# State phase: transposes of inputs and decayed keys moved from TensorE to DMA, every fourth weight cast moved from GpSimd to VectorE

### What does this kernel compute?

```python
u = rmsnorm(h, norm_g)
proj = u @ w_in                       # q, k, v, gate, g_low
log_a = log_sigmoid(g_low @ w_gate2 + b_gate) / 16
# recurrence over the positions, per head:
new_state = exp(b_last) * state + einsum('bhsd,bhsv->bhdv', k * exp(b_last - b), v)
```

### Which lines change?

The input blocks are transposed by `dma_start_transpose` from `xnp` straight into `uTp`, and the decayed keys from `kdT` into `kdn`; the TensorE transposes and the VectorE copies out of PSUM go. SyncE issues these transposes from its in-order queue, each between the loads of its step. Of the 56 weight chunks every fourth (14) is cast by VectorE, one step later in the list than its load; the other 42 stay on GpSimd.

```diff
+    def w_cast(n):
+        if n < 0:
+            return w_pool(-1)
+        return w_vec(n // 4) if n % 4 == 3 else w_pool(3 * (n // 4) + n % 4)
+    behind = 1 if NQ >= 28 else 0
+    casts_at = [*w_now, ()]
...
         def _(sp):
+                elif st[0] == "xT":
+                    b = st[1]
+                    sp.wait_ge(*p["xn"](b))
+                    sp.wait_ge(*p_uT[b % 4](b // 4 - 1))
+                    sp.wait_ge(*p["kT"](4 * (b // 4 - 2) + 3))
+                    sp.dma_start_transpose(out=uTp[b // 4 % 2][:, :, (b % 4) * 128:(b % 4 + 1) * 128],
+                                           in_=xnp[b % NXN][:, :]).then_inc(p_uT[b % 4].sem, 16)
+                elif st[0] == "ktr":
+                    q = st[1]
+                    nb = width(q // 4) // 128
+                    sp.wait_ge(*p["kdT"](q))
+                    sp.wait_ge(*p["G"](q - 2, 1))
+                    sp.dma_start_transpose(out=kdn[q % 2][:, 0:nb, :],
+                                           in_=kdT[q % 2][:, 0:nb * 128]).then_inc(p_kdn[q % 2].sem, 16)
...
         def _(pe):
-                if op == "xT":
-                    pe.wait_ge(*p["xn"](q))
-                    pe.wait_ge(*t_free(st))
-                    for k in range(8):
-                        last = pe.transpose(out=bkb(t_bank(st))[:, k * 128:(k + 1) * 128],
-                                            in_=xnp[q % NXN][:, k * 128:(k + 1) * 128], identity=ident[:, :])
-                    last.then_inc(p["xT"].sem, 1)
...
-                    pe.wait_ge(*p["uT"](min(4 * q + 3, NPRE - 1)))
+                    for b in range(4 * q, min(4 * q + 4, NPRE)):
+                        pe.wait_ge(*p_uT[b % 4](b // 4))
...
-                elif op == "ktr":
-                    pe.wait_ge(*p["kdT"](q))
-                    pe.wait_ge(*t_free(st))
-                    for c in range(width(pp) // 128):
-                        last = pe.transpose(out=bkb(t_bank(st))[:, c * 128:(c + 1) * 128],
-                                            in_=kdT[q % 2][:, c * 128:(c + 1) * 128], identity=ident[:, :])
-                    last.then_inc(p["ktr"].sem, 1)
...
-                    pe.wait_ge(*p["kdn"](q))
+                    pe.wait_ge(*p_kdn[q % 2](q // 2))
...
         def _(dve):
-                if op == "xT":
-                    dve.wait_ge(*p["xT"](q))
-                    dve.wait_ge(*p["kT"](4 * (pp - 2) + 3))
-                    dve.tensor_copy(out=uTp[pp % 2][:, :, (q % 4) * 128:(q % 4 + 1) * 128],
-                                    in_=bkb(t_bank(st)).rearrange("p (k t) -> p k t", k=8)).then_inc(p["uT"].sem, 1)
+                if op == "w" or (st == ("gt", 0) and behind):
+                    for n in [i for i in casts_at[q - behind if op == "w" else NQ - 1] if i % 4 == 3]:
+                        _, dst, w, g = rest[n]
+                        dve.wait_ge(*w_rest[n % 4](n // 4))
+                        dve.tensor_scalar(out=dst, in0=wst[n % 4][:, 0:w], scalar1=g, scalar2=None,
+                                          op0=ALU.mult).then_inc(w_vec.sem, 1)
...
-                elif op == "ktr":
-                    nb = width(pp) // 128
-                    dve.wait_ge(*p["ktr"](q))
-                    dve.wait_ge(*p["G"](q - 2, 1))
-                    dve.tensor_copy(out=kdn[q % 2][:, 0:nb, :],
-                                    in_=bkb(t_bank(st))[:, 0:nb * 128].rearrange("p (c t) -> p c t", c=nb)).then_inc(p["kdn"].sem, 1)
...
         def _(pool):
-                    for n in w_now[st[1]]:
+                    for n in [i for i in w_now[st[1]] if i % 4 != 3]:
```

More of the change, by code:

```diff
@@ L182, in build_program @@
     p = {}
-    for name in ("sq", "rrl", "rr", "xn", "xT", "uT", "gl", "glT", "z", "ze", "zl", "c", "nce", "ee", "dec",
-                 "kT", "kdT", "ktr", "kdn", "gb", "gt", "gts", "s", "ss", "sb"):
+    for name in ("sq", "rrl", "rr", "xn", "gl", "glT", "z", "ze", "zl", "c", "nce", "ee", "dec",
+                 "kT", "kdT", "gb", "gt", "gts", "s", "ss", "sb"):
         p[name] = Signal(nc, "p_" + name)
@@ L187, in build_program @@
     p["Ga"] = Signal(nc, "p_Ga", 2)
+    p_uT = [Signal(nc, f"p_uT{i}", unit=16) for i in range(4)]
+    p_kdn = [Signal(nc, f"p_kdn{i}", unit=16) for i in range(2)]
     p_x = [Signal(nc, f"p_x{i}", unit=16) for i in range(4)]
@@ L192, in build_program @@
     w_rest = [Signal(nc, f"w_rest{i}", unit=16) for i in range(4)]
-    w_cast = Signal(nc, "w_cast")
+    w_pool = Signal(nc, "w_pool")
+    w_vec = Signal(nc, "w_vec")
     def chunks_k():
@@ L295, in build_program @@
                 ("gt", 2), ("s", 1), ("gb", 3), ("gt", 3), ("s", 2), ("s", 3)]
-    t_uses = [st for st in order_p if st[0] in ("xT", "ktr", "gt")]
+    t_uses = [st for st in order_p if st[0] == "gt"]
     def t_bank(st):
@@ L304, in t_free @@
         if u < 0:
-            return p["uT"](-1)
-        return p[{"xT": "uT", "ktr": "kdn", "gt": "gts"}[t_uses[u][0]]](t_uses[u][1])
+            return p["gts"](-1)
+        return p["gts"](t_uses[u][1])
     with nc.Block() as block:
@@ L321, in _ @@
             sp.wait_ge(*w_cast(len(rest) - 1))
+            sp.wait_ge(*w_cast(len(rest) - 2))
         @block.tensor
@@ L327, in _ @@
                 pp, h = q // 4, q % 4
-                if op == "xT":
-                    pe.wait_ge(*p["xn"](q))
-                    pe.wait_ge(*t_free(st))
-                    for k in range(8):
-                        last = pe.transpose(out=bkb(t_bank(st))[:, k * 128:(k + 1) * 128],
-                                            in_=xnp[q % NXN][:, k * 128:(k + 1) * 128], identity=ident[:, :])
-                    last.then_inc(p["xT"].sem, 1)
-                elif op == "gl":
+                if op == "gl":
                     w = width(q)
-                    pe.wait_ge(*p["uT"](min(4 * q + 3, NPRE - 1)))
+                    for b in range(4 * q, min(4 * q + 4, NPRE)):
+                        pe.wait_ge(*p_uT[b % 4](b // 4))
                     pe.wait_ge(*p["kdT"](4 * q - 2))
@@ L384, in _ @@
                     pe.wait_ge(*w_cast(len(rest) - 1))
+                    pe.wait_ge(*w_cast(len(rest) - 2))
                     pe.wait_ge(*p["ss"](q - 2))
@@ L448, in _ @@
                 pp, h = q // 4, q % 4
-                if op == "xT":
-                    dve.wait_ge(*p["xT"](q))
-                    dve.wait_ge(*p["kT"](4 * (pp - 2) + 3))
-                    dve.tensor_copy(out=uTp[pp % 2][:, :, (q % 4) * 128:(q % 4 + 1) * 128],
-                                    in_=bkb(t_bank(st)).rearrange("p (k t) -> p k t", k=8)).then_inc(p["uT"].sem, 1)
-                elif op == "z":
+                if op == "w" or (st == ("gt", 0) and behind):
[4 more added lines that the diff above has]
+                                          op0=ALU.mult).then_inc(w_vec.sem, 1)
+                if op == "z":
                     w = width(pp)
@@ L467, in _ @@
                     dve.wait_ge(*p["ee"](q))
-                    dve.wait_ge(*p["ktr"](q - 2))
+                    dve.wait_ge(*p_kdn[q % 2](q // 2 - 1))
                     dve.tensor_tensor(out=kdT[q % 2][:, 0:w], in0=bk[(P_K0, P_K1)[q % 2]][:, 0:w], in1=ee[q % 2][:, 0:w],
                                       op=ALU.mult).then_inc(p["kdT"].sem, 1)
-                elif op == "ktr":
-                    nb = width(pp) // 128
-                    dve.wait_ge(*p["ktr"](q))
-                    dve.wait_ge(*p["G"](q - 2, 1))
-                    dve.tensor_copy(out=kdn[q % 2][:, 0:nb, :],
-                                    in_=bkb(t_bank(st))[:, 0:nb * 128].rearrange("p (c t) -> p c t", c=nb)).then_inc(p["kdn"].sem, 1)
                 elif op == "G":
@@ L503, in _ @@
                         pool.tensor_scalar(out=dst, in0=wst[n % 4][:, 0:w], scalar1=g, scalar2=None,
-                                           op0=ALU.mult).then_inc(w_cast.sem, 1)
+                                           op0=ALU.mult).then_inc(w_pool.sem, 1)
     m = Plan(nc, after_s)
@@ L554, in build_program @@
     OUT_S = NTILE // TPS + 1
-    done = [p[n](NPRE - 1) for n in ("sq", "rrl", "rr", "xn", "xT", "uT")]
+    done = [p[n](NPRE - 1) for n in ("sq", "rrl", "rr", "xn")]
     done += [p[n](NP4 - 1) for n in ("gl", "glT")]
-    done += [p[n](NQ - 1) for n in ("z", "ze", "zl", "c", "nce", "ee", "dec", "kT", "kdT", "ktr", "kdn")]
+    done += [p[n](NQ - 1) for n in ("z", "ze", "zl", "c", "nce", "ee", "dec", "kT", "kdT")]
+    done += [p_uT[i]((NPRE - 1 - i) // 4) for i in range(4)] + [p_kdn[i]((NQ - 1 - i) // 2) for i in range(2)]
     done += [p[n](3) for n in ("gb", "gt", "gts", "s", "ss", "sb")] + [p[n](NQ - 1, 1) for n in ("G", "Ga")]
```

### What did one profiled run look like?

How to read it: one execution, slowest core, us unless ns; L and a number is a source line. 1 busy time by engine, 2 the same in 40 slices (tenths; PEclk the granted TensorE clock), 3 DMA queues, 4 the chain that set the end, 5 groups by cost and what they waited for, 6 DMA issues and landing times. The chain is left out here.

```text
span 2705.1 us, 50405 instructions; the slowest of 8 cores (2689.3 to 2705.1 us)
## 1 busy us (share of the span) xinstructions
PE 2271.8 (84%) x13558; PEld 1036.5 (38%) x13558; DVE 1557.5 (58%) x2627; ACT 1553.8 (57%) x3176; POOL 1113.0 (41%) x1141
## 2 busy tenths in 40 slices
PE   2778589999999999999994048999999999999974
PEld 1333234344444444444441013444444444444433
DVE  1556356666444444444442226877778777778753
ACT  3665354555566666666662336766666666666631
POOL 0658122232122122221210026776767776777640
PEclk9999899999999999999997568999999999999985
DMA  4555224343100001000003932434333343333421
GB/s 121 200 178 185 92 95 136 127 140 122 40 32 32 32 32 47 32 32 32 32 32 126 289 94 54 83 85 90 77 77 83 81 97 75 77 83 83 87 67 61
DMA packets 260995, 239.48 MB, mean 89 GB/s; under 512 B 202081, under 2 KB 206817, under 8 KB 260658
## 3 DMA queue, kind: packets, MB, share of 16 engines
q1 hardware_dynamic: 260722, 236.26, 31.3%
HBM read 135.67 MB, written 57.15 MB: 71 GB/s over the span
## 5 line engine op out<-in xcount | busy, mean ns | idle before, releaser
L708 PE MATMUL bank<-Wa_in,uT 128*128 128x512 bf16 x2720 | 638.7, 381 | 0.1
L1097 POOL TENSOR_SCALAR Sbf<-S,ebl 128x512 bf16<-128x512 f32 x128 | 200.6, 1567 | 830.2 <-DVE S L1008 783.5
L1397 PE MATMUL bank<-Wb_in,uTb 128*128 128x512 bf16 x2112 | 508.5, 385 | 8.2 <-DVE kn L1546 4.7
L708 PEld LDWEIGHTS bank<-Wa_in,uT 128*128 128x128 bf16 x2720 | 253.7, 98 | 295.0 <-issue 18.2
L1397 PEld LDWEIGHTS bank<-Wb_in,uTb 128*128 128x128 bf16 x2112 | 193.6, 99 | 250.6 <-issue 52.2
L1520 ACT ACTIVATE PT<-bank 128x1024 bf16<-128x1024 f32 x256 | 260.9, 1019 | 33.4 <-PE bank L1426 33.2
L1579 DVE TENSOR_TENSOR PT<-PT,LU 128x1024 bf16<-128x1024 bf16 x256 | 245.7, 960 | 48.6 <-ACT PT L1520 45.2
L1447 PE MATMUL bank<-Wb_out,ogTb 128*128 128x512 bf16 x1024 | 245.9, 384 | 11.6 <-DMA ogTb<-ogb 9.8
L810 PE MATMUL bank<-Wa_out,ogT 128*128 128x512 bf16 x1056 | 251.8, 382 | 1.9 <-DVE ogT L1026 1.0
L1645 POOL TENSOR_TENSOR qm<-qm,qm 128x512 f32<-128x512 f32 x132 | 215.9, 1635 | 24.9 <-DVE qm L1563 24.9
L1657 POOL TENSOR_TENSOR ogb<-onrm,sgate 128x512 bf16<-128x512 f32 x128 | 157.7, 1232 | 104.6 <-DVE onrm L1593 104.1
(11 more groups left out here) (243 smaller groups left out, 3966.0 us busy)
## 6 DMA issues: line engine op xcount, KB each, us to landing
xb<-h1s SPq DMA_DIRECT2D x35, 512.0 KB, 3.6
xt<-x_main SPq DMA_DIRECT2D x33, 512.0 KB, 3.6
h1s<-xt SPq DMA_DIRECT2D x33, 512.0 KB, 2.6
wst<-a_w_in SPq DMA_DIRECT2D x32, 512.0 KB, 6.1
Ss<-state_s SPq DMA_DIRECT2D x64, 256.0 KB, 2.9
st_s<-Ss SPq DMA_DIRECT2D x64, 256.0 KB, 3.0
xb<-b_w_in SPq DMA_DIRECT2D x32, 512.0 KB, 6.3
y_main<-xb SPq DMA_DIRECT2D x32, 512.0 KB, 2.6
```

The lines of the kernel that those rows point to most:

```text
L708: last = pe.matmul(bk[bank][:, :], lhsT=uT[m_ % 2][:, k, :], rhs=Wa_in[:, k, c0:c0 + 512], start=k == 0, stop=k == 7)
L1097: pool.tensor_scalar(out=Sbf[h][:, :], in0=S[h][:, :], scalar1=ebl[m_ % 3][:, h:h + 1], scalar2=None, op0=ALU.mult).then_inc(a["Sbf"].sem, 1)
L1397: last = pe.matmul(bk[bank][:, :], lhsT=uTb[fj(j) % 2][:, k, :], rhs=W[:, k, c0:c0 + 512], start=k == 0, stop=k == 7)
```

### How long did it take before?

| | before |
| --- | --- |
| time, median of 3 runs | 2705.88 us (2704.61 to 2708.93) |
| profiled execution, its time | 2706.82 us |
| span of its slowest core | 2705.1 us (cores 2689.3 to 2705.1) |
| state phase in that span | about 32 to 300 us |
| TensorE, VectorE, ScalarE, GpSimd busy over the span | 84%, 58%, 57%, 41% |
| granted TensorE clock, mean | 0.948 to 0.951 on all cores |

### Faster or slower?

The edit cost 0.9% of the run time.

The kernel became slower: 2731.19 us against 2705.84 us (medians of four runs each), a ratio of 1.009 with a 95% interval of 1.0073 to 1.0108, about 25 us. Executions in which one die ran over 1% longer than the other at a lower granted clock are left out of all ratios, and of two experiments too few others were left for an interval; two mild ones of the kernel before (2722.5 and 2732.9 us) are kept, without which the ratios of the first four experiments would be about 0.0004 higher.

The account below looks back on a forecast made before the run. ScalarE was taken to set the pace in the state phase. Terms 1.1 (first group) + 1 (later groups) + 0.5 (end) - 1 (sums) gave about 1.5 us of loss: 2707 us, range 2699 to 2717 us.

Parts of the forecast that it names:

- Where the time is set: Middle of the state phase: ScalarE sets the 6.80 us step; removed TensorE and VectorE work waits, so almost nothing gained.
- The later group starts: Before each of seven later groups, DMA transposes come level with the copies or up to 1 us later; 1 us likely.
- The first group: Start of the state phase: the first group waits for its fourth block's DMA transpose; 1.1 us added.
- The end of the phase: End of the state phase: the last keys' transpose lies on the chain of products G; 0 to 1 us added.
- The casts: State phase: 14 casts on VectorE, 0.75 to 1.0 us each, fit into what the removed copies leave free.
- less stretched sums: VectorE's running sums in the state phase: fewer GpSimd casts take away about 1 us of stretching.
- The way to a slower kernel: Transposes land after some 6 us, later groups start 1.7 us late, keys' products late; about 2720 us; slower 0.22.

Follow-up runs that it names:

- the first four experiments: Against the kernel before: inputs by DMA alone 1.0096; keys by DMA alone 1.0003; casts on VectorE alone 1.0021; whole change with 52 weight loads left out 1.0052.

### Why was the prediction wrong?

**Where the time is set: right.** It said that ScalarE's chain sets a step of 6.80 us and that taking transposes and copies off TensorE and VectorE gains nothing. The step after is again 6.80 us, with the same 1.80 us wait.

**The later group starts: this step failed.** It said that, before each of the seven later groups, "a transpose by DMA comes at the same time, or up to 1 us later beside the loads: 0 to 3 us in all, 1 us likely". Measured: ScalarE's waits at these starts grew from 1.6 to 22.5 us, and the stretch between first and last gate copy by 16.5 us (median of the cores). The main cause of the slowdown is that the inputs go by DMA transposes: moving the inputs alone gave the whole loss (ratio 1.0096), moving the keys alone 1.0003. In the change as made 16.5 of the 24.3 us that the state phase lost were lost at these starts. With the inputs alone by DMA, one step, 6.8 us, of lead for their transposes brought the waits down to 4.4 us and the last gate copy 14.5 us forward. But the ratio fell only from 1.0096 to 1.0078, with intervals that overlap, as a second path was as late by then (see the end of the phase).

Three things were missed in that step. First, the landing of 3.1 us was read from the last phase; in the state phase a transpose stands behind a load of the input just issued and beside the weight loads, and the median is 5.3 us. At one group start it was 6.7 us, from the issue at 210.30 us to the start of the gate matmuls at 217.02 us. With 52 of the 56 weight loads left out the median was 4.4 us. Second, the chain had 0.4 us to spare: gate matmuls that ended at 200.58 us were wanted by ScalarE at 200.99 us. The prediction compared the arrival of the transposes with the copies and did not price how little could slip. Third, TensorE's clock. With no transposes of its own and the inputs late, TensorE stood idle 3.43 us, where it had been 1.68 us, and the gate matmuls behind that ran at a granted clock of 0.52 of full speed, the 1.2 GHz level, against 1.00 at the same place before:

```profile
217.02:220.54 3.52, 3.52 (x8) 0.91 (x8) 0.00 (x0) 0.00 (x0) 0.94 (x2) 0.52 0.96 340
```
```profile
199.00:201.00 2.00, 1.57 (x8) 0.45 (x5) 1.08 (x2) 1.53 (x5) 1.53 (x2) 1.00 0.65 266
```

(Busy time by engine in a stretch, after and before; the third number from the end is the granted clock, then the share of the DMA engines and GB/s.) That made 1.89 us into 3.52 us on ScalarE's path. Eight matmuls whose result nobody reads, put ahead of the wait, brought back the 1.89 us, took the waits of the later starts from 22.5 to 13.2 us and brought the last gate copy forward by 7.9 us, the next phase by 5.0 us. The Trainium skill, "TensorE: Matmul & The Clock Gate", section "Part 1: The HAM clock gate (the "warmup" mystery)", says that "the default state is throttled, and activity releases the throttle"; the trace agrees, with 0.52 after the idle time and 1.00 for the matmuls that follow at 221.81 us. The idle time just before a group of matmuls didn't decide it alone: in the same trace eight matmuls behind 2.46 us of idle time took 3.29 us, and eight behind 2.90 us took 1.89 us.

**The first group: mis-sized.** 1.1 us were put on it; the first gate copy came 2.7 us later (medians; 2.4 us on the slowest cores).

**The end of the phase: mis-sized, and a path was left out.** It was given 0 to 1 us; from the last gate copy to the next phase it took 5.1 us more. The prediction looked at the last transpose of the keys alone. With the keys alone by DMA the end came 6.4 us later; SyncE was held by weight loads that stand in its queue ahead of these transposes. It also put at nothing what the transposes do to the weight loads. Before, SyncE ran ahead in this phase and began the loads of `a_w_out` at 218.2 us; with the whole change it began them at 245.4 us, as each transpose in its queue waits for its block or its buffer. GpSimd's last cast, which the last products need, ended at 275.9 us before, 5.3 us ahead of these products, at 301.7 us with the whole change, 4.9 us ahead of them, and at 303.6 us with the inputs alone by DMA, where TensorE waited 2.2 us for it. With the inputs alone and the lead it ended at 298.4 us, and TensorE waited 12.4 us. So two paths ran late side by side, the group starts and the weights, and mending one alone gives little.

**The casts: cheap, but not a gain.** 0.75 to 1.0 us each were expected; twelve of the 14, those of 1024 columns, took 872 ns (eight, into `Wa_in`) and 763 ns (four, into `Wa_out`) on average. The gain of 1 us from less stretched sums was there: with the casts alone moved, ScalarE waited 60.2 us for the sums, 61.9 us before. But in all that kernel had a ratio of 1.0021, some 5 us slower, with 4.6 us more of waiting for the gate matmuls, so the term as a whole had the wrong sign; in the whole change the copy that they may delay is gone, and their share wasn't measured there.

**The way to a slower kernel.** The prediction had the right one as its rival, landing after some 6 us and group starts late, and put 1.7 us on each start for about 2720 us, a time that its own range, up to 2717 us, left out. ScalarE waited 3.2 us at each (22.5 us over seven), as the slow clock came on top.

What stays open: with the inputs alone by DMA, the waits at the starts gone and the queue in better order (the transpose of a group's first block one step later) the kernel was still 1.0073 of before. 6.8 us of the 13.0 us left in the state phase are the wait for the last cast. The first of the last products ran there at a granted clock of 0.50, behind these 6.8 us of idle time, against 1.00 before; whether keeping TensorE busy would bring that back was not tried.

### What carries over to other kernels?

An engine relieved of work gains nothing where it waits for another; ask instead how much spare time the path has that now gets longer, here 0.4 us. Take the latency of a transfer from a stretch as loaded as the one it is moved to, and give a DMA transpose its lead in the order of work before replacing an on-chip one. Then ask what stands behind it in the in-order queue: here the weight loads, of which none depended on a transpose, came 27 us later. Work that TensorE does beside the critical path can be what keeps its next matmuls at full clock, as eight matmuls with an unread result did here.

### What did the runs show of the hardware that was not expected?

DMA transposes move in small packets and take much of the DMA engines' time for their bytes. The queue's row (packets, MB, the packets' time as a share of 16 engines' span) before and after:

```profile
q1 hardware_dynamic: 260722, 236.26, 31.3%
```
```profile
q1 hardware_dynamic: 310354, 248.46, 34.2%
```

The 63 transposes add 49632 packets and 12.2 MB, about 246 bytes a packet. The packets' time grows from 846.7 us (31.3% of 2705.1 us) to 933.6 us (34.2% of 2729.7 us), by 86.9 us, which would be 140 GB/s. That isn't a fixed price of a transpose. With the inputs alone by DMA the time grew by 68.0 us for 8.1 MB, with the keys alone by 68.7 us for 4.1 MB, that is 120 and 59 GB/s, and with no transpose at all but the casts moved it differed by 6.7 us. The two single growths together are more than that of the whole change, so the figure depends on what else is under way. The loads before ran in one stretch at 196 GB/s with the engines 0.56 busy, that is 350 GB/s:

```profile
80.00:110.00 30.00, 24.01 (x131) 10.36 (x129) 18.10 (x29) 18.66 (x37) 19.64 (x8) 0.93 0.56 196
```
```profile
80.00:110.00 30.00, 20.72 (x66) 7.05 (x67) 14.04 (x21) 16.62 (x34) 12.00 (x5) 0.78 0.86 224
```

The first line is the stretch from 80 to 110 us of before, the second of after: 14% more bytes, but the share of the DMA engines goes from 0.56 to 0.86, and the granted clock over the stretch from 0.93 to 0.78. The Trainium skill, "DMA: Bandwidth & Descriptors", section "Latency and other measured facts", gives 261 GB/s for a transpose by DMA with a non-contiguous middle dimension. No run here measures the bandwidth of a transpose by itself, so that figure is neither confirmed nor refuted; by the packets' time the transposes here came to 59 to 140 GB/s.
